# Denominators of two mLSTM heads at once, output rows' statistics in one piece, another order of XM tiles

## The diff under test

Three edits, in all engines' programs:

- `hidden` for one head becomes `hidden_pair` for two: the denominators of both heads are read by one instruction with a step of 512 elements (column 256 of each bank), first the maximum with the exponential, then the maximum with minus the denominator, then one reciprocal for both; the two products follow. It waits for both heads' `sums`. Ten counts of semaphore `dh` per chunk instead of sixteen, so every wait on it is numbered anew.
- `out_stats(a-1, 0)` and `out_stats(a-1, 1)` both go to the end of chunk 1, behind its `hidden_stats`; POOL's `out_rstd` goes behind `hidden_rstd` of chunk 1. `hidden_stats` of chunk 3 goes to the end of the chunk, ahead of PA's tiles.
- The XM tiles of the next block: before, one ahead of the first transposes and then 2, 2, 2, 1 behind the four groups; now one ahead and then 1, 2, 2, 2.

```diff
 # PE: sums
-            e.wait_ge(s.dh, 4 * (n - 1))
+            e.wait_ge(s.dh, 5 * (n // 2 - 1) + 4 + n % 2)
 # PE
-                xm_tiles(a + 1, 2 * p + 1, min(2 * p + 3, 8))
+                xm_tiles(a + 1, *((1, 2), (2, 4), (4, 6), (6, 8))[p])
 # ACT
-                for j in range(2 * p + 1, min(2 * p + 3, 8)):
+                for j in ((1,), (2, 3), (4, 5), (6, 7))[p]:
                     xm_copy(a + 1, j)
 # DVE
-    def hidden(a, t, h):
+    def hidden_pair(a, t, p):
...
-        e.wait_ge(s.num, 4 * ci + h + 1)
-        e.tensor_scalar(dc[:, 4 + h:5 + h], ps[:, 256:257], -1.0, None, ALU.mult).then_inc(s.dh)
+        e.wait_ge(s.num, 4 * ci + 2 * p + 2)
+        e.tensor_tensor(dc[:, 0:2], g.b012[:, 256:1024:512], g.gx4[:, 32 + 4 * t + 2 * p:34 + 4 * t + 2 * p],
+                        ALU.max).then_inc(s.dh)
         e.wait_ge(s.dh, n + 1)
-        e.scalar_tensor_tensor(dc[:, h:h + 1], ps[:, 256:257], dc[:, 4 + h:5 + h],
-                               g.gx4[:, 32 + 4 * t + h:33 + 4 * t + h], ALU.max, ALU.max).then_inc(s.dh)
+        e.scalar_tensor_tensor(dc[:, 0:2], g.b012[:, 256:1024:512], -1.0, dc[:, 0:2], ALU.mult, ALU.max).then_inc(s.dh)
         e.wait_ge(s.dh, n + 2)
-        e.reciprocal(dc[:, 8 + h:9 + h], dc[:, h:h + 1]).then_inc(s.dh)
+        e.reciprocal(dc[:, 2:4], dc[:, 0:2]).then_inc(s.dh)
         e.wait_ge(s.dh, n + 3)
-        e.scalar_tensor_tensor(g.hg[tb][:, h * 256:(h + 1) * 256], ps[:, 0:256], dc[:, 8 + h:9 + h],
-                               g.om[:, t, h * 256:(h + 1) * 256], ALU.mult, ALU.mult).then_inc(s.dh)
+        for hh in range(2):
+            h = 2 * p + hh
+            e.scalar_tensor_tensor(g.hg[tb][:, h * 256:(h + 1) * 256], g.b012[:, hh * 512:hh * 512 + 256],
+                                   dc[:, 2 + hh:3 + hh], g.om[:, t, h * 256:(h + 1) * 256],
+                                   ALU.mult, ALU.mult).then_inc(s.dh)
...
-            if a and t == 2:
-                out_stats(a - 1, 1)
...
-            hidden(a, t, 0)
-            hidden(a, t, 1)
+            hidden_pair(a, t, 0)
             fill_out(f[4])
-            hidden(a, t, 2)
-            hidden(a, t, 3)
+            hidden_pair(a, t, 1)
             fill_out(f[5])
-            if t < 3:
-                hidden_stats(a, t)
-            if a and t == 0:
+            hidden_stats(a, t)
+            if a and t == 1:
                 out_stats(a - 1, 0)
+                out_stats(a - 1, 1)
...
-            if j == 1:
-                hidden_stats(a, 3)
 # POOL
-            if a and t == 2:
+            if a and t == 1:
                 out_rstd(a - 1)
```

More of the change, by code:

```diff
@@ L1166, in scalar_program @@
         if a:
-            e.wait_ge(s.dh, 64 * a)
+            e.wait_ge(s.dh, 40 * a)
         om_sigmoid(a, 0)
@@ L1412, in out_rows @@
         if n is None:
-            n = 28 * a + 8 * c + t
+            n = 28 * a + 4 * c + t
         ps = full(key)
@@ L1503, in hidden @@
         dc = g.dcol
-        if h == 0:
+        if p == 0:
             if t == 0:
@@ L1508, in hidden @@
                 e.wait_ge(s.ah, 4 * (ci - 1))
[L1509 to L1512, removed]
-        e.wait_ge(s.num, 4 * ci + h + 1)
-        e.tensor_scalar(dc[:, 4 + h:5 + h], ps[:, 256:257], -1.0, None, ALU.mult).then_inc(s.dh)
+        n = 5 * (2 * ci + p)
+        if n:
+            e.wait_ge(s.dh, n)
+        e.wait_ge(s.num, 4 * ci + 2 * p + 2)
+        e.tensor_tensor(dc[:, 0:2], g.b012[:, 256:1024:512], g.gx4[:, 32 + 4 * t + 2 * p:34 + 4 * t + 2 * p],
+                        ALU.max).then_inc(s.dh)
         e.wait_ge(s.dh, n + 1)
-        e.scalar_tensor_tensor(dc[:, h:h + 1], ps[:, 256:257], dc[:, 4 + h:5 + h],
-                               g.gx4[:, 32 + 4 * t + h:33 + 4 * t + h], ALU.max, ALU.max).then_inc(s.dh)
+        e.scalar_tensor_tensor(dc[:, 0:2], g.b012[:, 256:1024:512], -1.0, dc[:, 0:2], ALU.mult, ALU.max).then_inc(s.dh)
         e.wait_ge(s.dh, n + 2)
-        e.reciprocal(dc[:, 8 + h:9 + h], dc[:, h:h + 1]).then_inc(s.dh)
+        e.reciprocal(dc[:, 2:4], dc[:, 0:2]).then_inc(s.dh)
         e.wait_ge(s.dh, n + 3)
-        e.scalar_tensor_tensor(g.hg[tb][:, h * 256:(h + 1) * 256], ps[:, 0:256], dc[:, 8 + h:9 + h],
-                               g.om[:, t, h * 256:(h + 1) * 256], ALU.mult, ALU.mult).then_inc(s.dh)
+        for hh in range(2):
[3 more added lines that the diff above has]
+                                   ALU.mult, ALU.mult).then_inc(s.dh)
     def hidden_stats(a, t):
@@ L1532, in hidden_stats @@
         for h in range(4):
-            e.wait_ge(s.dh, 4 * (4 * ci + h + 1))
+            e.wait_ge(s.dh, 10 * ci + (4, 5, 9, 10)[h])
             e.bn_stats(g.bn2[:, h, :], g.hg[tb][:, h * 256:(h + 1) * 256]).then_inc(s.bh)
```

## The computation

```python
num = w_inter[..., None] * num_inter + einsum('bhcts,bhcsd->bhctd', smat, v)
den = w_inter * den_inter + sum(smat, axis=-1)
h = num / maximum(abs(den), exp(-m_t))[..., None]        # 4 heads of 256, chunks of 128 tokens
hm = sigmoid(o_m) * h
hm = _layer_norm(hm) * mh_norm_w + skip_m * xc           # statistics over each head's 256
y_m = (hm * silu(z_m)) @ w_pm
merged = sigmoid(g_a) * y_att + sigmoid(g_m) * y_m
res = alpha * x + gate[:, None] * (merged @ w_out)
out = _layer_norm(res) * ln_g + ln_b                     # statistics over 1024
```

## Where the time went without the edit

| | |
|---|---|
| Median of 3 runs | 2342.24 us (2329.09 to 2489.64) |
| The profiled execution | 2346.89 us |
| its span, slowest core | 2345.3 us (cores: 2307.7 to 2345.3) |
| PE busy | 1954.0 us (83%) |
| DVE busy | 1511.0 us (64%) |
| ACT busy | 1191.8 us (51%) |
| POOL busy | 155.8 us (7%) |

### Profiler output for the unedited kernel

The page is one execution under the profiler, slowest core; times in us unless marked ns, Lnnn a source line. Parts: engine busy times, 40 slices in busy tenths (PEclk is TensorE's granted clock), DMA queues, the critical chain, the costliest instruction groups (busy, mean ns, idle before and its releaser), DMA issues.

```text
span 2345.3 us, 39532 instructions; the slowest of 8 cores (2307.7 to 2345.3 us)
## 1 busy us (share of the span) xinstructions
PE 1954.0 (83%) x10948; PEld 989.8 (42%) x10948; DVE 1511.0 (64%) x3668; ACT 1191.8 (51%) x2410; POOL 155.8 (7%) x312
## 2 busy tenths in 40 slices
PE   6888678998997888887888788788788788878865
PEld 2355345655554534343334344343334333434432
DVE  5433345787886446766767676767675676666776
ACT  2434566777787746354354345445435435534540
POOL 0000001000000100101000100100100100000001
PEclk8866767899998989999999999999999999989987
DMA  9865977544545631532452452452262254245241
GB/s 245 189 158 129 142 152 136 102 109 102 113 118 128 157 129 66 195 119 73 146 197 73 144 199 73 140 203 89 92 215 91 72 181 162 73 144 198 73 144 72
DMA packets 146993, 313.13 MB, mean 134 GB/s; under 512 B 48864, under 2 KB 97248, under 8 KB 128352
## 3 DMA queue, kind: packets, MB, share of 16 engines
q1 hardware_dynamic: 100592, 251.95, 32.9%
q0 software_dynamic: 46192, 58.66, 13.5%
HBM read 279.31 MB, written 71.70 MB: 150 GB/s over the span
## 4 chain that ended last, share of the span: by engine, by line
PE 52%; DMA 13%; DVE 12%; ACT 11%; issue 10%; POOL 1%; DVEq 1%; SPq 0%; ACTq 0%; POOLq 0%
PE pj L537 7%; PE pj L759 7%; PE pj L535 6%; PE pj L576 6%; DMA wst<-wbf 5%; PE pj L738 5%; DMA od<-Ot 5%; PE pj L556 2%; PE pj L749 2%; PE pj L777 2%; DVE u L1419 2%; ACT Pb L1037 2%; DVE xr L1463 1%; ACT hT_all L998 1%; DVE Cst L1496 1%
## 5 line engine op out<-in xcount | busy, mean ns | idle before, releaser
L759 PE MATMUL pj<-hT,wst 128*128 128x512 bf16 x1024 | 282.1, 408 | 26.3 <-DVE u L1419 22.1
L576 PE MATMUL pj<-wst,hT_all 128*128 128x512 bf16 x1024 | 275.1, 418 | 1.9 <-DVE t L1259 1.3
L535 PE MATMUL pj<-hT,wst 128*128 128x512 bf16 x1024 | 236.2, 385 | 18.7 <-DMA wst<-wbf 9.4
L1037 ACT ACTIVATE Pb<-sm,Ot 128x256 bf16<-128x256 f32 (+1 forms) x384 | 181.7, 477 | 97.0 <-DVE Ot L1358 96.9
L1358 DVE CUSTOM_DVE_ANT_0 sm<-b,mask_b 128x256 f32<-128x256 f32 (+1 forms) x384 | 129.1, 391 | 133.7 <-DMA od<-Ot 66.1
L537 PE MATMUL pj<-wst,hT 128*128 128x512 bf16 x768 | 190.2, 403 | 27.7 <-DMA wst<-wbf 22.5
L576 PEld LDWEIGHTS pj<-wst,hT_all 128*128 128x128 bf16 x1024 | 106.9, 107 | 125.5 <-issue 67.4
L535 PEld LDWEIGHTS pj<-hT,wst 128*128 128x128 bf16 x1024 | 98.7, 99 | 140.4 <-issue 35.2
L1395 DVE SCALAR_TENSOR_TENSOR cacc<-xmT,convw,cacc 128x512 f32<-128x512 bf16 x192 | 144.3, 751 | 20.8 <-DVE cacc L1392 0.9
L759 PEld LDWEIGHTS pj<-hT,wst 128*128 128x128 bf16 x1024 | 98.3, 103 | 130.9 <-issue 57.3
L738 PE MATMUL pj<-yminT,wst 128*128 128x512 bf16 x512 | 126.4, 413 | 22.3 <-DVE yminT L1556 22.3
(11 more groups left out here) (211 smaller groups left out, 3718.7 us busy)
## 6 DMA issues: line engine op xcount, KB each, us to landing
wst<-wbf SPq DMA_DIRECT2D x128, 1024.0 KB, 5.5
od<-Ot SPq DMA_DIRECT2D x96, 260.0 KB, 4.2
MO<-od POOLq DMA_DIRECT2D x24, 1040.0 KB, 14.2
xt<-x SPq DMA_DIRECT2D x32, 512.0 KB, 8.4
xr<-x SPq DMA_DIRECT2D x32, 512.0 KB, 7.5
y<-xr SPq DMA_DIRECT2D x32, 512.0 KB, 7.0
wbf<-w_in POOLq DMA_DIRECT2D x11, 1024.0 KB, 16.1
Vr<-vd POOLq DMA_DIRECT2D x18, 512.0 KB, 5.5
```

The source lines that it names most:

```text
L535: m = e.matmul(ps, w[:, k, c0:c0 + 128], g.hT[:, k, :], start=k == 0, stop=k == 7)
L576: m = e.matmul(ps, g.hT_all[:, k, t * P:(t + 1) * P], w[:, k, :], start=k == 0, stop=k == 7)
L759: m = e.matmul(ps, w[:, k, j % 4 * 128:(j % 4 + 1) * 128], g.hT[:, k, :], start=k == 0, stop=k == 7)
L1037: e.activation(g.Pb[G % 2][:, jj, lo:256], g.sm[G % 2][:, jj, lo:256], AF.Exp, scale=-1.0, bias=g.Ot[G % 4][:, jj, 128:129], accum_out=g.O ...
```

## Measured

Run time went down by 2.9%.

| | before | after |
|---|---|---|
| median of 6 runs, us | 2335.66 | 2305.38 |
| lowest of 6 | 2321.67 | 2262.56 |
| ratio of the undisturbed runs | | 0.9712, interval 0.967 to 0.9753 |
| profiled execution, slowest core's span | 2345.3 | 2262.7 |

At 2330 us, about the middle of the runs of before, 0.9712 is 67 us less, 58 to 77.

What follows compares the result with a forecast made beforehand. Bound: TensorE stopping for late VectorE work, three places in the chunk steps and a fourth ahead of PM. Terms: 7 x (0.6 + 2.3 + 4.1 + 1.0) = 56, 7 x 2.7 = 19, less 1: 74, so 2268 us; range 2238 to 2304.

Steps and rivals of the forecast that it cites:

- Gate tile of chunk 2: Chunks 0 and 1, blocks 1 to 7: the last output row's bank comes free 0.6 us earlier; PE's wait falls from 3.11.
- To the fourth state step: From chunk 2's gate tile on: the mid-chunk wait of 2.03 us goes, moved statistics cost 0.7; 2.3 us less per block.
- To the first state step of chunk 3: From chunk 2's fourth state step: DVE's wait for GpSimd goes, both engines' paths come out even; 4.1 us less per block.
- To the third `sums`: In chunk 3: full clock saves a microsecond and the pair's first output comes only 0.1 later; 1.0 us less per block.
- PA: To the first XM tile: about 2.4 us of PE idle, absorbed by slack before XM's weights; 0, bounds -1 and +2.
- XM to PM: First XM tile to PM, blocks 0 to 6: the new tile order starts PM at 17.6 us, not 18.59; 1.0 less.
- PM: Its 64 matmuls run at full clock after a shorter gap: 13.9 us instead of 15.61, 1.7 less per block.
- The pair: Two heads' DVE work takes 1.64 us, not 2.48, saving 1.66 a chunk; PE loses about 0.45 to 0.55 at `sums(2)`.
- the pair saves nothing where it counts: Rival: DVE does not end chunks 1 and 2, so 23 us of the gain are lost, giving 2291; chance 0.05.
- The clock: Chunk 2's gate stretch: one block in five at low clock after the change, the others at full clock.
- half gain: Rival: the clock does not come back because waits of 1.7 to 2.4 us remain; 39 us, giving 2303; chance 0.15.
- The transfers behind PM: The loads behind PM (MO, ZM, ZA) start from PM's end, so they move along with it.

Runs made afterwards that it cites:

- E3: The kernel before with only the XM tiles in the new order; ratio 0.9945, 13 us faster (5 to 21).
- E1: The kernel before with only the pair of heads; ratio 1.0001 (0.9969 to 1.0034).
- E5: The changed kernel with single heads instead of the pair, fills as they were; ratio 0.9718, 66 us faster than before.
- E2: The kernel before with only the statistics moved, chunk 3's head statistics ahead of PA included; ratio 0.9768, 54 us faster (42 to 66).
- E4: The changed kernel with PE's fills moved behind the second and fourth sums of a chunk; ratio 0.9647, 82 us faster than before.
- E7: E4 with the first halves' output-row statistics back at the end of chunk 0; ratio 0.9586, 96 us faster than before.
- E9: The kernel before with only POOL's order in chunk 2 turned round, output rows' deviation ahead of the heads'; ratio 0.9793, 48 us faster.

## Review

### Why the prediction was right, and where it was not

The direction, the size and the main mechanism, DVE's order and its wait for POOL, hold: 67 us (58 to 77) against 74 forecast, 65.1 in the stage. What is missing in the stage is PA's 4.4, 2 of XM and the rest's 3. The pair's share was misjudged. Term by term, block 4:

- **Gate tile of chunk 2, -0.6.** Its wait was to be about 1.7; it is 1.66 in every block.
- **To the fourth state step, 12.1 (11.8 at full clock).** 11.87. The `vt` copy was to be 0.7 late; 0.73.
- **To the first state step of chunk 3, 15.4.** 15.43, with a wait of 0.34 where I had both paths equal.
- **To the third `sums`, 9.4.** 9.03.
- **PA, 2.4 us of waiting, no change of XM's start: the wait right, the term not.** 2.48. But XM starts 11.72 us after PA's first tile and not 11.16, and over the seven blocks PA is 4.4 longer. The step that failed is the slack, read from block 4 as 1.76 us, enough for the 1.5 put on it. Before, the first XM tile waited for its weights in 44 of 56 cases (seven blocks, eight cores), for 1.4 us on average; in the other twelve PA itself ended the stretch. After, it waits for them in twelve cases only, and PA itself ends the stretch in the others.
- **XM to PM, -1.0: missed in this block.** 18.36, 0.2 less. The step that failed is that transposes 1 go 4.8 us after XM's start. They went at 5.56 and PE waited 1.50. I had counted XM tile, transposes and outputs, and left out what stands ahead of the first output on DVE: `out_final` of row 3, at 1645.82 and 1647.19 in the timeline of DVE below, and the first output only behind it. Block 0 has no output rows, and there the forecast comes out (the second fence): transposes 1 go at 4.87, and PM starts at 17.66 where 17.6 was forecast. In E3, where chunk 3's head statistics don't hold DVE up ahead of PA, XM gives its 1.0 a block (6.9 in seven).
- **PM, -1.7.** 13.97 against 13.9 forecast.

```profile
1645.82 1.27 DVE L1463 SCALAR_TENSOR_TENSOR xr<-xr,mv,lng_bc 128x1024 f32<-128x1024 f32 x1
1647.19 1.28 DVE L1466 SCALAR_TENSOR_TENSOR xr<-xr,rs,lnb_bc 128x1024 f32<-128x1024 f32 x1
1648.40 0.74 DVE L1556 SCALAR_TENSOR_TENSOR u<-tA,mhw,cacc 128x512 f32<-128x512 bf16 x1
```
```profile
917.94 1.89 PE L535 MATMUL pj<-hT,wst 128*128 128x512 bf16 x8
...
922.81 0.61 PE L906 MATMUL tA<-ident_b,hn 128*128 128x128 bf16 x8 [0.81 <-DVE u L1556]
...
935.60 13.97 PE L738 MATMUL pj<-yminT,wst 128*128 128x512 bf16 x64 [0.85 <-ACT xmT L990]
```

- **The pair: mis-sized, and its worth misjudged.** The small instructions cost 0.16 each and not 0.22, cheaper than I took. But the wait ahead of the third `sums`, forecast at 0.45 to 0.55 us, is 0.7 in chunks 0 to 2 and 1.36 in chunk 3, 26.8 in all where 0.5 in each chunk would be 16. The 1.32 us from the end of one `sums` to the start of the next left out the hand-overs between the engines: in chunk 2 it is 1.54, of which 0.11 is before DVE starts and 0.14 before PE does. Chunk 3, put down as 0.1 later than now, is (1.36 against 1.26). I let the pair carry -0.6 in chunk 1 and a share of the DVE path in chunk 2, and made "the pair saves nothing where it counts" a rival with 0.05. E1 and E5 show that outcome: 0 us alone, and 0 us within the change. The way to it is another than the rival's, which had DVE not end chunks 1 and 2: chunk 1 did get shorter, by 2.2 us in E1, and the wait at `sums` ate it. That the sum didn't suffer is partly luck: the statistics alone give 54 and the order of XM 13, and I had counted about as much for them. The terms of chunks 2 and 3 happen without the pair too (from the fourth `sums` of chunk 2 to the first state step of chunk 3, E2 takes 9.2 to 9.8 us and the change 9.4 to 9.6; 13.3 to 13.7 before). So the rival's outcome holds for the pair, and its price of 23 us does not.
- **The page on grouping** ("Perfetto Trace Analysis" of the Trainium skill, Optimizing Scalar/DVE Operations), which speaks against larger pieces on an engine that makes others wait, is borne out for the pair as placed (E1: 34 us less work on DVE, no time won), and it is not for the pair in E4. That both halves of the statistics in one piece cost something beside the other fills (E7) fits it as well; with the fills as they were it is not shown.
- **The clock.** The forecast took most of the gate tiles at full clock; after the 1.66 us all seven have 1.89 for eight matmuls, where six of seven had 2.86 to 3.57 before. In PA, after 2.48 us, the 24 matmuls took 5.82 in four blocks and 7.3 to 7.5 in four others, so the "half gain" rival was right about that one place: about 1.5 us where it happens. It was not slack: on this core XM then starts 11.7 us after PA's first tile, and 10.3 to 11.0 where the clock held.
- **The transfers behind PM** were to move along with PM's end. The wait for ZA's weights grew on the slowest core from 17.8 to 28.1 us, while on core 0 of the same execution it was 16.9; as the mean of the eight cores it went from 16.8 to 19.9. In E1, where no edit touches these loads, it was 23.3 on the slowest core. So some of the gain can be lost there, on some cores and runs, which fits the rest's 3.0 us. That XM lost any of its own is not shown: 19 were forecast, E3 has 18 in the stage, and 13 (5 to 21) by the ratio. What decides the landing time of these loads was not tried.

### What to carry to other kernels

Look for an engine that waits in order for a result that another engine computes late only because of its own order: here one line on POOL, with no work moved, gave 48 us alone (34 to 63), where the whole change gives 67, since everything behind the waiting instruction came late and the matmul clock fell. Work saved on an engine counts only at the point where another waits for it; an instruction for two heads also needs both inputs, so it has to come with enough work for the producer between the second input and the first use of the output. A stretch that waits for a transfer in one block need not do so in the next, so look at all of them before calling it slack. And count what stands ahead of the first instruction of a stage on each engine, not only the stage's own instructions.

### What the runs showed of the hardware

POOL's small instructions took two to five times as long while DVE worked on `out_final`'s wide fp32 rows in SBUF. The head statistics' instructions (the first two of chunk 1, all four of chunk 2) after the change, from the timeline of POOL in block 4:

```profile
1598.14 0.23 POOL L1812 TENSOR_SCALAR ve<-mv 128x4 f32<-128x4 f32 x1 [17.78 <-DVE mv L1540]
1598.53 1.04 POOL L1814 TENSOR_TENSOR rs<-ve,neg_half 128x4 f32<-128x4 f32 x1 [0.16 <-POOL ve L1812]
...
1617.40 1.08 POOL L1812 TENSOR_SCALAR ve<-mv 128x4 f32<-128x4 f32 x1 [12.41 <-DVE mv L1540]
1618.63 2.05 POOL L1814 TENSOR_TENSOR rs<-ve,neg_half 128x4 f32<-128x4 f32 x1
1620.82 0.41 POOL L1816 TENSOR_TENSOR nmr<-mv,rs 128x4 f32<-128x4 f32 x1
1621.39 1.30 POOL L1818 TENSOR_SCALAR nmr<-nmr 128x4 f32<-128x4 f32 x1 [0.16 <-POOL nmr L1816]
```

In chunk 2 they run beside the four instructions of `out_final`, which used to wait for POOL and now don't: 1.08 and 2.05 instead of 0.23 and 1.04, and POOL's busy time rose from 155.8 to 180.0 us with no instruction added. E9, where only POOL's order differs from before, has the same 1.08 and 2.05 in chunk 2. In chunk 1 DVE is at `bn_stats` beside them, and they are as fast as before. It cost no time that shows: ACT doesn't wait for chunk 2's result in any block. The page "Perfetto Trace Analysis" of the Trainium skill (Optimizing Scalar/DVE Operations) says that GpSimd and VectorE share an SBUF read port. The rows fit that, and no run isolates it.

A maximum over two elements in two PSUM banks, 512 elements apart, took 0.16 us. The read of one element that it replaces took 0.15, so no cost of the second bank shows.
